# Eight modulation slabs moved from before the experts to behind them, eight others summed by VectorE

### Which function is being tuned?

```python
def second_block(x, c, pos, ada_w, ada_b, ...):
    cond = jax.nn.silu(c)
    for i in range(DEPTH_2):
        mod = cond @ ada_w[i] + ada_b[i]
        sh1, sc1, g1, sh2, sc2, g2 = jnp.split(mod[:, None, :], 6, axis=-1)
        h = rms_norm_2(x) * (1.0 + sc1) + sh1
        ...                                   # i = 0: retention, i = 1: S5
        x = x + g1 * y
        h = rms_norm_2(x) * (1.0 + sc2) + sh2
        x = x + g2 * conv_ffn(h, ffn_w_up[i], ffn_conv_w[i], ffn_conv_b[i], ffn_w_down[i])
    return rms_norm_2(x) * final_norm_g
```

### What was edited?

The S5 layer's slabs come back into plain order. Attention multiplies four modulation slabs instead of seven, one each in steps 8, 10, 12 and 14 (before: steps 0, 1, 3, 5, 7, 9 and 11). The five slabs of the gap go; 16 filler products (`keep_busy`) stand in place of four of them. Behind the experts the retention layer's last eight slabs take the places that eight S5-layer slabs had (two on TensorE, six summed); four S5-layer slabs stay at the head of the first feed-forward part; the S5 layer's other eight are loaded between that part's weights into three spare ring slots and summed by VectorE, with eight summed row products and one more column turn on TensorE there.

```diff
-STEP_SLABS = [1, 1] + [0, 1] * 5 + [0, 0] * 2
+STEP_SLABS = [0] * 8 + [1, 0] * 4
...
-MOD_KEYS = ([("ada", s) for s in range(12)] + [("ada2", 0, s) for s in range(12)]
-            + [("ada2", 1, s) for s in (0, 1, 2, 3, 4, 5, 10, 11, 6, 7, 8, 9)])
+MOD_KEYS = [("ada", s) for s in range(12)] + [("ada2", layer, s) for layer in range(2) for s in range(12)]
...
-GROUP_END = [4, 8, 12, 16, 19, 24, 26, 32, 36]
-ROWS_BANK = [4, None, 7, 0, 1, 7, 5, 4, 6]
-GAP_KEYS = MOD_KEYS[19:24]
-SUMMED = MOD_KEYS[4:12] + MOD_KEYS[26:32]
-SUMMED_1 = 8
+GROUP_END = [4, 8, 12, 16, 18, 24, 28, 36]
+ROWS_BANK = [4, None, 7, 0, 5, 4, 6, 7]
+FFN_SUMMED = MOD_KEYS[28:36]
+SUMMED = MOD_KEYS[4:12] + MOD_KEYS[18:24] + FFN_SUMMED
+SUMMED_1, SUMMED_2 = 8, 14
...
+FFN_SUMMED_AFTER = {1: (0, 4), 2: (4, 6), 3: (6, 8)}
...
         for s in range(11):
             slab(("up", layer, s), 2)
             if layer == 0 and s == 0:
-                chunk(("cols", 8))
+                chunk(("cols", 6))
+            if layer == 0 and s == 6:
+                chunk(("cols", 7))
+            if layer == 0:
+                for key in FFN_SUMMED[slice(*FFN_SUMMED_AFTER.get(s, (0, 0)))]:
+                    slab(key, 0)
...
-        if key == ("up", 0, 2):
-            for n in range(4):
-                held.append((queue.pop(0)[0], SLABS[("s5in", 1)] + (2 if n < 2 else 4)))
+        if key == FFN_SUMMED[0]:
+            spare = [queue.pop(0) for _ in range(4)]
+            held = [(at, SLABS[("s5in", 1)] + (2 if n < 2 else 4)) for n, (at, _) in enumerate(spare)]
+            del spare[2]
...
-            for key in GAP_KEYS[:2]:
-                modulation_rows(key)
+            keep_busy(8, 7)
             pe.wait_ge(mix_ready, 1)
...
             norm(2)
-            for key in GAP_KEYS[2:4]:
-                modulation_rows(key)
+            keep_busy(8, 7)
...
-            modulation_rows(GAP_KEYS[4])
...
-            modulation_cols(5)
...
+            def ffn_sums():
+
+                summed_rows(7, SUMMED_2, len(SUMMED))
+
...
                 for s in range(11):
                     features(("up", layer, s), lambda k: h2[:, k, :], 2,
-                             first=h_tiles(5 + 2 * layer) if s == 0 else None)
+                             first=h_tiles(5 + 2 * layer) if s == 0 else None,
+                             within=ffn_sums if layer == 0 and s == 4 else None)
                     if layer == 0 and s == 0:
-                        modulation_cols(8)
+                        modulation_cols(6)
+                    if layer == 0 and s == 6:
+                        modulation_cols(7)
...
                 if layer == 0:
-                    modulation(8)
...
+                    dve.wait_ge(normed_ready, 4 * norm_turn(5) + 4)
+                    sum_modulation(SUMMED_2, SUMMED_2 + 3)
+                    modulation(6)
+                    copied(dve, ("cols", 6))
...
+                    sum_modulation(SUMMED_2 + 3, len(SUMMED))
```

More of the change, by code:

```diff
@@ L185, in attention_slabs @@
 def attention_slabs():
-    keys = iter(MOD_KEYS[12:19])
+    keys = iter(MOD_KEYS[12:16])
     steps = [[next(keys) for _ in range(n)] for n in STEP_SLABS]
@@ L206, in retention_steps @@
 def retention_steps():
-    steps = [("rs", 0), ("sums", 7), ("rs", 1)]
+    steps = [("rs", 0), ("sums", 5), ("rs", 1)]
     for h in range(RET_HEADS):
@@ L214, in retention_steps @@
             steps += [("rs", h + 2)]
-    return steps + [("cols", 7), ("rout", 0), ("rvar", RET_HEADS - 1), ("rout", 1)]
+    return steps + [("cols", 5), ("rout", 0), ("rvar", RET_HEADS - 1), ("rout", 1)]
 RET_STEPS = retention_steps()
@@ L277, in plan @@
     take_turns(0, 1, 2, 3)
-    for key in GAP_KEYS[:2]:
-        slab(key, 0)
     slab("wo0", 2)
     slab("wo1", 2)
-    for key in GAP_KEYS[2:]:
-        slab(key, 0)
     chunk(("norm", 2), ("router", 0), ("htok", 0), ("htok", 1), ("logits", 0), ("htok", 2), ("htok", 3))
     take_turns(3, 2)
-    chunk(("pos", 0), ("gates", 0), ("cols", 5))
+    chunk(("pos", 0), ("gates", 0))
     take_turns(0, 1, 2, 3)
@@ L289, in plan @@
     chunk(("norm", 3))
-    for key in MOD_KEYS[24:26]:
+    for key in MOD_KEYS[16:18]:
         slab(key, 0)
     slab(("rq", 0), 2)
-    chunk(("cols", 6))
+    chunk(("cols", 4))
     slab(("rq", 1), 2)
@@ L298, in plan @@
         slab(("rv", s), 2)
-        for key in SUMMED[SUMMED_1 + 2 * s:SUMMED_1 + 2 * s + 2]:
+        for key in SUMMED[SUMMED_1:SUMMED_2][2 * s:2 * s + 2]:
             slab(key, 0)
@@ L310, in ffn @@
         if layer == 0:
-            slab(MOD_KEYS[32], 0)
+            slab(MOD_KEYS[24], 0)
         chunk(("norm", 5 + 2 * layer))
         if layer == 0:
-            for key in MOD_KEYS[33:]:
+            for key in MOD_KEYS[25:28]:
                 slab(key, 0)
@@ L348, in slot_at @@
 def slot_at(n):
-    return (n + 1) % RING
+    return (n + 3) % RING
 def places():
@@ L366, in places @@
     for key in SLAB_KEYS[SLABS_1:]:
-        if key == ("up", 0, 2):
-            for n in range(4):
-                held.append((queue.pop(0)[0], SLABS[("s5in", 1)] + (2 if n < 2 else 4)))
+        if key == FFN_SUMMED[0]:
+            spare = [queue.pop(0) for _ in range(4)]
+            held = [(at, SLABS[("s5in", 1)] + (2 if n < 2 else 4)) for n, (at, _) in enumerate(spare)]
+            del spare[2]
         if key == ("glu", 2):
             queue = held + queue
-        at, freed[key] = queue.pop(0)
+        among = spare if key in FFN_SUMMED else queue
+        at, freed[key] = among.pop(0)
         loads[at] += 1
         slot[key], full[key] = at, 16 * loads[at]
-        queue.append((at, key))
+        among.append((at, key))
     return slot, full, freed, [at for at, _ in held]
@@ L540, in transformer_blocks_kernel @@
         ro = cut(4, T)
-        turned_rows = [flat(rg[:, 0:2, :]), rot[:, 0, :], con("decay")[:, 0:BANK]]
+        turned_rows = [flat(rg[:, 0:2, :]), rot[:, 0, :], con("decay")[:, 0:BANK], flat(rstd[:, 0:2, :])]
         ret_sums = arena[:, cos2_at:cos2_at + 2 * T].rearrange("p (a b) -> p a b", b=T)
@@ L544, in transformer_blocks_kernel @@
         spare = consts[:, CONST["rope_perm"][0]:CONST["rope_perm"][0] + 1024]
-        mod_sums += [a.rearrange("p (s n) -> p s n", n=BANK) for a in (flat(sq[:, 0:4, :]), spare, flat(ro))]
+        mod_sums += [a.rearrange("p (s n) -> p s n", n=BANK) for a in (flat(sq[:, 0:4, :]), spare, flat(ro),
+                     flat(sq[:, 0:4, :]), flat(sq[:, 4:8, :]), con("decay")[:, BANK:3 * BANK], flat(rstd[:]))]
         after_decay = con("decay")
@@ L888, in norm_turn @@
             return NORM_ORDER.index(i)
-        AFFINE = {0: 1, 1: 1, 2: 2, 3: 3, 5: 3, 6: 4, 7: 5}
+        AFFINE = {0: 1, 1: 1, 2: 2, 3: 3, 5: 4, 6: 5, 7: 6}
         def summed_in(n):
@@ L901, in rows_of @@
         def rows_of(group):
-            return rows[:, (group + 1) % 2, :] if group < 6 else turned_rows[group - 6]
+            return rows[:, (group + 1) % 2, :] if group < 4 else turned_rows[group - 4]
         block = ctx.enter_context(nc.Block())
@@ L1547, in loop_full @@
                 return lambda j: pe.wait_ge(ring_full[slot_at(MOE_0 + j)], i * 32 + 16 * loads_of(j, HELD_SLABS))
-            copied(pe, ("cols", 5))
             experts(moe, 2, 0, first_full, first_tile, first=True)
@@ L1570, in _ @@
             end(ins)
-            for key in MOD_KEYS[24:26]:
+            for key in MOD_KEYS[16:18]:
                 modulation_rows(key)
             features(("rq", 0), lambda k: h2[:, k, :], 2, first=h_tiles(3))
-            modulation_cols(6)
+            modulation_cols(4)
             features(("rq", 1), lambda k: h2[:, k, :], 2)
@@ L1601, in _ @@
                 if kind == "sums":
-                    summed_rows(7, SUMMED_1, len(SUMMED))
+                    summed_rows(5, SUMMED_1, SUMMED_2)
                     continue
@@ L1671, in ffn @@
                     pe.wait_ge(rout_added, 1)
-                    modulation_rows(MOD_KEYS[32])
+                    modulation_rows(MOD_KEYS[24])
                 if layer:
@@ L1684, in ffn @@
                     features(("up", layer, s), lambda k: h2[:, k, :], 2,
-                             first=h_tiles(5 + 2 * layer) if s == 0 else None)
+                             first=h_tiles(5 + 2 * layer) if s == 0 else None,
+                             within=ffn_sums if layer == 0 and s == 4 else None)
                     if layer == 0 and s == 0:
-                        modulation_cols(8)
+                        modulation_cols(6)
+                    if layer == 0 and s == 6:
+                        modulation_cols(7)
                     if layer == 0 and 4 <= s < 8:
+                        if s == 4:
+                            pe.wait_ge(rows_copied, rows_copy(7))
                         turn_g(s - 4)
@@ L1871, in copy_rows @@
                     act.wait_ge(q_ready, 9)
-                elif group < 6 and group:
-                    read_ready(act, ("cols", group - 2))
```

(48 more changed lines are left out.)

### What did one profiled run look like?

How to read it: one execution, slowest core, us unless ns; L and a number is a source line. 1 busy time by engine, 2 the same in 40 slices (tenths; PEclk the granted TensorE clock), 3 DMA queues, 4 the chain that set the end, 5 groups by cost and what they waited for, 6 DMA issues and landing times.

```text
span 2066.0 us, 24454 instructions
## 1 busy us (share of the span) xinstructions
PE 1958.7 (95%) x9820; PEld 1233.4 (60%) x9820; DVE 632.7 (31%) x1401; ACT 392.6 (19%) x759; POOL 201.1 (10%) x274
## 2 busy tenths in 40 slices
PE   7999999999898999989899999999999999999998
PEld 5645654433333443333334375788888889888887
DVE  3767342213212222112122255331004216210421
ACT  3125211110111111101111021220113215320211
POOL 0000000000000000000000000010745932200000
PEclk9999999999999999999999999999999999999999
DMA  9987799999999999999999996834343342634330
GB/s 373 367 306 247 272 378 407 427 425 426 429 428 429 429 428 429 428 429 428 429 428 428 414 365 221 319 112 145 121 163 123 140 166 95 237 135 146 112 112 21
DMA packets 120080, 615.40 MB, mean 298 GB/s; under 512 B 5344, under 2 KB 9568, under 8 KB 90560
## 3 DMA queue, kind: packets, MB, share of 16 engines
q1 hardware_dynamic: 118240, 604.43, 73.2%
q0 software_dynamic: 1760, 9.83, 1.3%
HBM read 613.20 MB, written 1.05 MB: 297 GB/s over the span
## 4 chain that ended last, share of the span: by engine, by line
PE 71%; DMA 20%; DVE 5%; ACT 2%; issue 1%; SPq 1%; POOL 1%; DVEq 0%; ACTq 0%; POOLq 0%
PE psum L1074 32%; PE psum L1439 20%; DMA ring<-in_w_in_dram 17%; PE psum L1085 3%; PE psum L1394 2%; PE psum L1405 2%; DMA arena<-in_cT_dram 2%; PE psum L1316 1%; PE psum L1589 1%; PE psum L1189 1%; DMA ring<-in_w_out_dram 1%; PE psum L1775 1%; PE psum L1121 1%; PE psum L1460 1%; PE psum L1217 1%
## 5 line engine op out<-in xcount | busy, mean ns | idle before, releaser
L1439 PE MATMUL psum<-ring,arena 128*64 128x512 f32 (+1 forms) x3200 | 687.4, 603 | 63.8 <-DMA ring<-in_w_in_dram 62.4
L1074 PE MATMUL psum<-arena,ring 128*128 128x256 f32 (+1 forms) x3072 | 680.4, 384 | 2.2 <-ACT arena L1862 1.4
L1074 PEld LDWEIGHTS psum<-arena,ring 128*128 128x128 f32 x3072 | 581.7, 190 | 99.0 <-issue 18.8
L1439 PEld LDWEIGHTS psum<-ring,arena 128*64 128x64 f32 (+1 forms) x3200 | 222.2, 135 | 502.7 <-issue 432.2
L1995 ACT ACTIVATE arena<-psum 128x512 f32<-128x512 f32 (+1 forms) x144 | 79.1, 571 | 730.5 <-PE psum L1439 724.9
L2575 DVE TENSOR_SCALAR arena<-consts,arena 128x64 f32<-128x64 f32 (+2 forms) x64 | 15.7, 309 | 317.3 <-PE psum L1439 317.3
L2896 DVE SCALAR_TENSOR_TENSOR consts<-psum,smalls,consts 128x255 f32<-128x255 f32 (+1 forms) x88 | 38.4, 478 | 229.9 <-ACT consts L2140 229.1
L2600 DVE TENSOR_TENSOR arena<-psum,arena 128x512 f32<-128x512 f32 x60 | 38.5, 683 | 221.6 <-PE psum L1460 221.6
L2557 DVE SCALAR_TENSOR_TENSOR x<-psum,mod,x 128x256 f32<-128x256 f32 x128 | 55.6, 479 | 136.0 <-PE psum L1405 135.9
L3068 POOL DMA_DIRECT2D arena<-in_pos_dram x1 | 0.5, 541 | 907.4 <-PE psum L1568 907.4
L1405 PE MATMUL psum<-arena 128*128 128x256 f32 (+1 forms) x272 | 68.1, 392 | 3.6 <-issue 1.5
(11 more groups left out here) (397 smaller groups left out, 1657.2 us busy)
## 6 DMA issues: line engine op xcount, KB each, us to landing
ring<-in_w_in_dram SPq DMA_DIRECT2D x120, 2048.0 KB, 17.1
ring<-in_w_out_dram SPq DMA_DIRECT2D x60, 2048.0 KB, 17.2
ring<-in_w_ada_dram SPq DMA_DIRECT2D x36, 2048.0 KB, 13.7
ring<-in_w_up_dram SPq DMA_DIRECT2D x22, 2048.0 KB, 7.9
ring<-in_w_ret_dram SPq DMA_DIRECT2D x12, 2048.0 KB, 16.4
ring<-in_w_down_dram SPq DMA_DIRECT2D x16, 1408.0 KB, 5.9
ring<-in_w_qkv_dram SPq DMA_DIRECT2D x4, 2048.0 KB, 20.1
ring<-in_w_in_dram SPq DMA_DIRECT2D x8, 1024.0 KB, 17.6
```

The lines of the kernel that those rows point to most:

```text
L1074: ins = nc.tensor.matmul(bank(c)[:, at:at + n], w[:, k, m * P:m * P + P], r, start=(k == 0), stop=(k == k_tiles - 1))
L1439: ins = nc.tensor.matmul(psum[at:at + size, p, :], act[:, k, n:n + size], w, start=(k < 3 - halves), stop=(k >= KD - 3 + halves))
```

### How long did it take before?

| what | value |
|---|---|
| time, median of 3 runs | 2069.67 us (2069.56 to 2070.65) |
| span of the profiled execution | 2066.0 us (its own time is not listed) |
| TensorE busy | 1958.7 us (95%) |
| VectorE / ScalarE / GpSimd busy | 632.7 / 392.6 / 201.1 us |
| moved by DMA | 615.40 MB, mean 298 GB/s |
| chain that ended last, by engine | PE 71%, DMA 20%, DVE 5%, ACT 2% |

### Faster or slower?

Change in run time: +0.83%.

The changed kernel takes 2087.75 us (median of 4 runs, 2083.3 to 2092.3) against 2070.16 us before in the same comparison: 17.6 us slower, ratio 1.0083 with a 95% interval of 1.0069 to 1.0098. Its profiled run has a span of 2085.4 us, 19.4 us more than before; the runs of the changed kernel spread over 9 us, and one profile stands for one of them.

What follows compares the result with a forecast made beforehand. It took DMA to bound the kernel between 400 and 1180 us, with TensorE setting the experts' start and the end behind them. Sum: 2069.7 - 1.5 + 3.2, about 2071 us, between 2061 and 2078.

Steps and rivals of the forecast that it cites:

- No gain from taking 39 us of transfers away ahead of the experts: Ahead of the experts: eight 2 MB slabs fewer to load, 39 us, not counted, since earlier loads fill the same buffers and wait.
- The prediction's sign for it: Just before the experts: DMA share 0.75 in 270 to 280 us, next four loads issued only at 277.11 us.
- The first eight steps gain about 5.5 us: Attention's first eight steps: paced by TensorE at about 4 us, without five slabs by the softmax loop at 3.6 us.
- The last eight steps lose about 5 us: Attention's last eight steps, at 3.93 us: four slabs behind the value products each hold the next scores back 1 to 1.5 us.
- The gap gains nothing; the start moves by 1.5 us in all: After attention: fillers replace four slabs at no gain, a 1.03 us column turn goes; experts start about 1.5 us earlier together.
- 3.2 us more behind the experts: Behind the experts, where TensorE sets the end: eight summed row products and a column turn of about 0.8 us add 3.2 us.
- VectorE's sums end before they are wanted: Behind the experts: VectorE's sums, some 50 us, should end before they are wanted.

### Why was the prediction wrong?

**The main cause of the 17.6 us.** Two placements, each on the path that sets the end. Four modulation slabs were put into attention steps where TensorE already had the value products; together they held up the scores of the next steps, and TensorE's clock fell: with them in steps 1, 3, 5 and 7 and nothing else changed the kernel took 2078.4 instead of 2087.75 us. And eight slabs were put into the first feed-forward part, where they delayed a weight slab and added work for TensorE: without them alone it took 2080.8 us. With both undone it took 2072.5 us, against 2069.8 us for the kernel before beside it; these last 2.7 us are not assigned. In the prediction's sum, the start of the experts was to come 1.5 us earlier and came 8.3 us later, the work behind them was to take 3.2 us more and took 6.8, and S5 took 4.1 us more in the profiled run.

**"No gain from taking 39 us of transfers away ahead of the experts": right.** The prediction said that all buffers are full before the experts start, so that earlier loads only wait. The first expert load moved from 231.3 to 182.7 us, and the experts ended 8.5 us later, because they started 8.3 us later. The DMA share was 0.31 between 260 and 270 us and 0.41 between 280 and 290 us: for most of that time the transfers waited for buffers. With the four slabs in steps 1, 3, 5 and 7 the experts started 2.5 us earlier than before and ended 2.7 us earlier. The prediction's sign for it was weak: before, the DMA share of 0.75 between 270 and 280 us followed on 1.02 in the 10 us ahead of it, so there the loads came in almost until the first expert rows.

**"The first eight steps gain about 5.5 us": wrong.** The prediction held these steps to be paced by TensorE, and expected 3.6 us a step without the slabs (which, against its 4 us, gives 3.2 us over eight steps and not 5.5). The scores of step 9 came only 1.2 us earlier (177.82 against 179.06 us). The chain before showed TensorE all the way because the slabs' products filled its waits; without them the scores stood in wait for ScalarE's exponentials (0.76 us of idle time before the scores of step 9), and a clean pair of steps still took 8.0 us. With four slabs put back into steps 1, 3, 5 and 7 a pair took 8.0 us as well, and the scores of step 9 came at 177.50 us: in that run slabs in those places cost nothing. One pair without slabs took 9.6 us, with the clock at 0.66 between 162 and 167 us.

**"The last eight steps lose about 5 us": the right mechanism, with the clock left out.** The prediction charged each of the four slabs 1 to 1.5 us of delay and put the clock at nothing; this is the step that carries the outcome. Between the scores of step 9 and step 15 10.3 us were lost: the three pairs of steps lost 1.9, 3.3 and 5.1 us (9.6, 11.2 and 13.5 us against 7.7, 7.9 and 8.3). The first pair ran at a clock of 1.00, so its 1.9 us are the delay alone. The second ran at 0.85; with four filler products in each of the attention steps 0, 1, 3, 5 and 7 added, the same pair with its slab ran at 1.00 and lost 1.7 us (9.61 against 7.87). The third ran at 0.75, with TensorE busy 13.4 of 13.5 us, and a slab's product in it took 3.57 us instead of 1.85 us; with the feed-forward slabs alone left out it ran at 0.86 and took 11.8 us. By estimate, clock times length, both give 10.1 us at full clock, 1.8 us more than before. So the delay comes to about 5.4 us, near the forecast, and the other 4.9 us went with the lower clock; only the share of the third pair is an estimate. The fourth slab, behind the last scores, cost nothing (9.2 us from there to the output products, as before). Moved one step earlier, where there are no value products, the four slabs left the clock of the second half at 1.00 and the end of attention at 212.7 us, against 221.2 us in the changed kernel and 212.1 us before.

Why the clock falls is not settled. In all four profiled runs with the slabs in these steps TensorE idled 1.19 us ahead of the scores of step 11 and again of step 13, and the clock fell near or behind them. With the slabs in steps 1, 3, 5 and 7 alone it idled 1.19 and 0.94 us there and the clock stayed at 1.00; with the feed-forward slabs left out as well it idled as long and the clock fell to 0.83 between 196 and 206 us, in steps that hold no slab.

**"The gap gains nothing; the start moves by 1.5 us in all": wrong in sum, right for the gap.** Between the end of attention and the first expert rows the changed kernel gained 0.9 us (56.6 instead of 57.5 us), near the 1.03 us of the column turn that went. The start moved 8.3 us the other way, by what the attention lost.

**"3.2 us more behind the experts": half of it.** The feed-forward part took 6.8 us more, and with the eight slabs left out no more than before (103.79 us from the second weight slab to the last part, both times). How the 6.8 us divide is read from one trace. The new row products took 1.85 us (forecast 2.45) and the column turn 0.79 us, as said. Two waits had been left out. A weight slab issued at 1505.98 us landed 16.0 us later, against a median of 7.9 us for such slabs before: it was queued behind modulation slabs while the DMA was full. Two slots were left to the weights there, as before, and one slab's products last 13.8 us, so TensorE stood idle 2.0 us. TensorE then waited 1.1 us for ScalarE to copy the rows. The last 1.0 us is not assigned. The full transfers, in the busy time by stretch of the kernel after (DMA share 1.05, against 0.54 before):

```profile
1500.00:1520.00 20.00, 20.00 (x92) 16.98 (x90) 19.33 (x22) 1.19 (x2) 19.50 (x23) 1.00 1.05 386
```

and of the kernel before:

```profile
1500.00:1520.00 20.00, 20.00 (x95) 17.60 (x94) 0.00 (x0) 1.79 (x3) 19.34 (x27) 1.00 0.54 196
```

**"VectorE's sums end before they are wanted": barely.** They took 60.6 us from the first to the last, not some 50, and ended at 1528.28 us, 0.9 us before TensorE used them.

**Not in the forecast: S5 took 4.1 us longer** in the profiled run, with the clock at 0.74 between 1770 and 1790 us, in code that the diff does not touch. The kernel before and one with the slabs moved to the first half of attention did not show it in their profiled runs; the others did (4.1 to 5.7 us), also the one with both placements undone, but for the one with fillers in that very place. It may be part of the 2.7 us that stay when both are undone; that is not shown. Why the clock falls there in some runs is open.

### What carries over to other kernels?

A step that the chain shows as TensorE's may be filled, not paced, by it: before work is taken out of a loop, look at what the loop would wait for without it, and before work is put in, at what already stands in the same step of that engine's queue. A delay that is priced at the full clock can cost twice that: here the waits that it brought went with a lower clock, and half of the loss was that. Loads issued earlier are worth only what the buffers have room for; if the transfers already stand still before the stage starts, only its start counts. Work moved to a stage with free engines still shares that stage's load queue: check how long a weight slab may take to land there, with the slots that are left.

### What did the runs show of the hardware?

Multiplying a row tile of a slab and adding it to a sum on VectorE (128x512, f32) took 752 ns while GpSimd was idle and 945 ns on average in the feed-forward part of the same kernel, where GpSimd was busy 19.5 of 20 us. From the list of instruction groups of the changed kernel, 1210 to 1330 us (busy us, mean ns | idle before):

```profile
L2293 DVE SCALAR_TENSOR_TENSOR sq<-ring,cond,sq 128x512 f32<-128x512 f32 x14 | 10.5, 752 | 0.5
```

and 1440 to 1560 us:

```profile
L2293 DVE SCALAR_TENSOR_TENSOR sq<-ring,cond,sq 128x512 f32<-128x512 f32 x28 | 26.5, 945 | 1.0
```

The transfers do not explain it: at 50 to 100 us of the kernel before the DMA moved 388 GB/s too, as much as in the feed-forward part, and the form took 752 ns there. GpSimd paid as well: one form that reads two SBUF operands (128x256, f32) took 621 ns on average in the kernel before, with VectorE all but idle between 1440 and 1540 us, and 1068 ns beside VectorE's sums, between 1471 and 1529 us of the changed kernel. The Trainium skill, "SBUF — State Buffer", section "Who interferes with whom", states that a VectorE instruction with two SBUF inputs contends with a GpSimd instruction that reads SBUF, for a port pair under an exclusive lock. The trace agrees with this rule: the form has two SBUF inputs and grew by 26%, and GpSimd's instructions that read SBUF grew too.

Fillers are no sure way to hold TensorE's clock. In the first half of attention, four filler products in each of five steps did not keep a stretch from 0.85 (152 to 162 us). In S5, six ahead of each of four waits were followed by a clock of 1.00 instead of 0.74 between 1770 and 1790 us, and the stage took 226.6 instead of 222.1 us. The same attention code, with the slabs in steps 1, 3, 5 and 7, ran at 1.00 in one run and at 0.91 to 0.94 in another.
